# Two score banks and four projection banks in PSUM while attention runs beside projections

### What is the reference?

```python
z = x @ w_in                                # q, k, v | pool | gates
q, k = apply_rope(heads(z_q)), apply_rope(heads(z_k))
y_attn = moba_attention(q, k, v)            # own block (causal) + top 3 of the past blocks of 256
y_pool = multiscale_pool(u_pool, w_pool, pool_scale)
mix = (g_attn * (y_attn @ w_branch_attn) + g_pool * (y_pool @ w_branch_pool)) @ w_out
x = layer_norm(ALPHA * x + mix, ln1_g, ln1_b)
x = layer_norm(ALPHA * x + conv_ffn(x), ln2_g, ln2_b)
```

### Which lines change?

One bank, `ps[2]`, moves from the rotation of the scores to the rotation of the projection tiles, for the time in which attention runs. Scores rotate through two banks instead of three, and projection tiles through four instead of three. Nothing else is changed.

```diff
@@ proj()
         for r in range(4):
             yield from v_tile(0, r)
-        GEN[:] = ps[5:]
+        GEN[:] = [ps[2]] + ps[5:]
         next(late)
@@ build_program()
-    SBK = [ps[0], ps[1], ps[2]]
+    SBK = [ps[0], ps[1]]
     ACC = [ps[3], ps[4]]
     LAG = 5
@@ attn()
-            sb = SBK[i % 3]
+            sb = SBK[i % 2]
```

### Where does the old version spend its time?

One profiled execution on the slowest core, in us unless ns is written; L12 is line 12 of the kernel. 1 busy time (PEld: TensorE's weight loads), 2 busy tenths in 40 slices (PEclk: granted clock), 3 DMA queues, 4 the chain that ended last, 5 costly groups with the idle time before them and its releaser, 6 DMA issues.

```text
span 964.7 us, 16930 instructions; the slowest of 8 cores (961.0 to 964.7 us)
## 1 busy us (share of the span) xinstructions
PE 931.1 (97%) x5014; PEld 475.5 (49%) x5014; DVE 586.1 (61%) x1055; ACT 459.1 (48%) x839; POOL 227.5 (24%) x233
## 2 busy tenths in 40 slices
PE   4998998999999999999999999999999999999996
PEld 1454554666666654444444444444444444444443
DVE  6949754663433343665478787862877666664756
ACT  2275576777777742346445655551004555553000
POOL 5634544411111112545123232210000000000000
PEclk9999999999999999999999999999999999999999
DMA  8963100431213258574465744597325544540221
GB/s 138 186 130 59 54 1 24 82 74 37 56 34 60 46 126 143 142 171 114 131 131 138 153 115 88 113 219 139 132 88 148 93 86 68 85 69 1 104 93 66
DMA packets 30970, 94.95 MB, mean 98 GB/s; under 512 B 4880, under 2 KB 8336, under 8 KB 30240
## 3 DMA queue, kind: packets, MB, share of 16 engines
q0 software_dynamic: 12688, 52.70, 32.4%
q1 hardware_dynamic: 18192, 41.17, 13.1%
HBM read 125.11 MB, written 16.78 MB: 147 GB/s over the span
## 4 chain that ended last, share of the span: by engine, by line
PE 92%; DVE 3%; issue 2%; DMA 1%; ACT 1%; POOL 1%; DVEq 0%; ACTq 0%; POOLq 0%
PE ps L419 91%; DMA xT<-xT 1%; PE ps L423 1%; POOL P L439 1%; DVE hT L439 0%; DVE t L439 0%; ACT cbuf L436 0%; DVE row L452 0%; DVE cbuf L452 0%; DVE PT L859 0%; ACT abuf L436 0%; DVE row L439 0%; ACT PT L436 0%; ACT gbuf L436 0%; DVE PLt L452 0%
## 5 line engine op out<-in xcount | busy, mean ns | idle before, releaser
L419 PE MATMUL ps<-x1T,wgu 128*128 128x512 bf16 x1408 | 310.9, 379 | 3.8 <-DVE hT L439 2.1
L419 PEld LDWEIGHTS ps<-x1T,wgu 128*128 128x128 bf16 x1408 | 137.2, 98 | 170.8 <-issue 7.7
L452 DVE SCALAR_TENSOR_TENSOR cbuf<-abuf,small,cbuf 128x512 f32<-128x512 f32 x176 | 145.4, 827 | 100.0 <-ACT cbuf L436 90.0
L436 ACT ACTIVATE PT<-ps 128x512 bf16<-128x512 f32 (+1 forms) x288 | 154.1, 572 | 85.2 <-PE ps L419 76.7
L419 PE MATMUL ps<-xT,wm 128*128 128x512 bf16 x512 | 126.2, 379 | 0.0
L419 PE MATMUL ps<-PT,Vp 128*128 128x256 bf16 (+1 forms) x584 | 106.3, 265 | 4.4 <-DVE PT L859 4.3
L419 PE MATMUL ps<-q,k 72*128 72x256 bf16 x576 | 107.2, 267 | 0.2
L436 ACT ACTIVATE abuf<-ps 128x512 f32<-128x512 f32 x88 | 52.3, 595 | 109.8 <-PE ps L419 109.8
L410 POOL DMA_DIRECT2D wgu<-wgu x44 | 23.9, 544 | 292.4 <-PE ps L419 292.1
L439 POOL TENSOR_TENSOR mix<-m,m 128x512 bf16<-128x512 f32 x32 | 41.6, 1298 | 176.0 <-DVE m L452 171.6
L419 PE MATMUL ps<-wdb,hT 128*128 128x512 bf16 (+1 forms) x363 | 80.6, 373 | 0.0
(11 more groups left out here) (111 smaller groups left out, 1036.3 us busy)
## 6 DMA issues: line engine op xcount, KB each, us to landing
wgu<-wgu POOLq DMA_DIRECT2D x44, 512.0 KB, 6.1
wm<-wm POOLq DMA_DIRECT2D x16, 768.0 KB, 8.8
xres<-x SPq DMA_DIRECT2D x16, 512.0 KB, 4.5
x1s<-row SPq DMA_DIRECT2D x16, 512.0 KB, 3.0
row<-x1s SPq DMA_DIRECT2D x16, 512.0 KB, 9.6
out<-row SPq DMA_DIRECT2D x32, 256.0 KB, 2.0
wda<-wd POOLq DMA_DIRECT2D x5, 512.0 KB, 8.5
wdb<-wd POOLq DMA_DIRECT2D x3, 768.0 KB, 21.5
```

The costliest lines, as they stand in the source:

```text
L419: S.op("pe", lambda e: e.matmul(out, lhsT, rhs, start=start, stop=stop), reads=[lhsT, rhs], writes=[out])
L436: S.op("act", lambda e: e.activation(out=out, in_=in_, func=func, **kw), reads=rd, writes=[out])
L452: S.op(eng, lambda e: e.scalar_tensor_tensor(out=out, in0=in0, scalar=scalar, in1=in1, op0=op0, op1=op1), reads=rd, writes=[out])
```

### How fast was the old version?

| | before |
|---|---|
| median of 3 runs | 965.54 us (965.23 to 967.13) |
| profiled execution, its own time | 966.26 us |
| its span, slowest core | 964.7 us |
| spans of the 8 cores | 961.0 to 964.7 us |
| TensorE matmul busy | 931.1 us, 97% |
| VectorE busy | 586.1 us, 61% |
| ScalarE busy | 459.1 us, 48% |
| GpSimd busy | 227.5 us, 24% |

### Faster or slower?

The kernel needs nearly the same time, 0.44% less.

The change makes the kernel faster by a little under half a per cent: 961.79 us (median of 8 runs) against 965.62 us for the kernel before, a ratio of 0.9956 with a 95% interval of 0.9947 to 0.9966. Medians of times count every run, while ratios and spans of cores leave the disturbed runs out (of the change one in eight, 1119.52 us, without which its median is 961.62 us). In the profiled execution (its own time 963.09 us) the slowest core spans 961.5 us where it spanned 964.7 us; the eight cores run from 957.4 to 961.5 us. The working instructions and their order are the same on every engine in the two traces; the 30 instructions fewer (16900 against 16930) are semaphore instructions. So all of the difference lies in waits and in the clock.

What follows compares the result with a forecast made beforehand. TensorE was taken to bound the stretch where attention runs beside the projections. The terms -2.5 - 0.3 - 1.2 + 0.2 = -3.8 us took 965.5 to about 961.7 us, range 959.3 to 965.0 us.

Steps and rivals of the forecast that it cites:

- The long wait: Projection tile at 158.10 us: with four banks it takes an empty one, and its 2.5 us wait goes whole.
- The wait near 82 us: 1.0 us bank wait where VectorE works without a break: most comes back as mask waits, 0.3 us counted as won.
- The clock: Stretch of lower granted clock behind the long wait: of a 1.7 us shortfall, about 1.2 us comes back.
- New waits on scores: Scores beside attention: a score bank must be emptied one score earlier; 0.2 us charged for scattered delays.
- The way to the other side: ScalarE lags at 32 gate evictions beside attention: 6.4 us lost against 2.8 us won, about 969 us; slower given 0.05.

### Why was the prediction right?

The prediction was 961.7 us and the kernel took 961.79 us. The main cause of the gain is one wait, outright: a pooling tile of chunk 3 (the last, as chunks count from 0) took the projection bank that VectorE was still emptying of rotary products, and TensorE stood still for 2.51 us, after which seven of eight cores of the profiled execution ran at a lower clock for some microseconds (0.83 on average from 155 to 165 us, 1.00 on all eight after the change). With the fourth bank in the rotation that tile finds an empty bank. The row biases, which carry the choice of past blocks, are transposed into a bank of the same rotation. With these transposes put ahead of the key pair and no bank moved, the tile finds an empty bank too, the wait is gone, and the median span of a core fell from 963.0 to 959.4 us, where the change brings 959.2 us. By the time of the slowest core that kernel took 963.18 us, 0.9971 of the kernel before against 0.9956 for the change; the two intervals overlap, and why it gained less there is open.

- **The long wait, 2.5 us, goes whole.** Right: the tile starts with no wait, 1.85 us before the rotary product that held it. With the change undone from the key pair ahead of that tile on, the wait was back (2.34 us) and the time was 965.56 us against 966.02 us before; the undoing itself added a wait of 1.10 us.
- **The wait near 82 us gives only 0.3 us.** Right: 0.98 us on the bank became 0.69 us on the causal mask at 88 us, 0.29 us won. VectorE was busy there for 9.2 of the 10 us from 80 to 90 us, so a tile that no longer waited for it left the next reader of its work to wait.
- **The clock gives back 1.2 us.** Right in kind, a little small. Two cores of the kernel before, one with the low clock and one without, differ by 1.68 us over the same instructions (11.45 and 9.77 us); seven of eight cores had the low clock, and none after the change. The whole shortfall of granted clock read from the two slices of 5 us, 1.7 us, was the better figure.
- **New waits on scores cost 0.2 us.** The size was too small and the place was wrong. The profile lists no wait of a score of the changed kernel for a bank; by the start times two scores behind the first of chunk 2 come 0.15 and 0.25 us late (168.34 and 170.28 us), each right behind the exponential that empties its bank, yet from the first to the fifth score of this chunk it takes no longer than before (4.03 against 4.19 us). What came instead is a wait of 0.48 us, 0.65 us counted from one score to the next beside the usual 1.30 us: the first score of chunk 2 came 2.81 us sooner (166.74 against 169.55 us), while the DMAs with its row biases, behind the keys in SyncE's queue, were issued only 0.48 us sooner (164.66 against 165.14 us). Removing a wait uncovered the one behind it; with the transposes put earlier these DMAs went out at 154.75 us, and that score waited for nothing.
- **The way to the other side, ScalarE lagging by over two scores, did not come about.** With two score banks alone the ratio was 1.0007 (0.9997 to 1.0017), and one score waited 0.62 us, behind the key means on ScalarE. In the dense stretch with the merge, after 200 us, no wait of a score is listed.

The sum with measured terms is -2.51 - 0.29 - 1.68 + 0.65 = -3.83 us. On the two profiled cores the same stretch, from the first scores (53.52 us before, 54.50 us after) to the first score of chunk 2, became 3.79 us shorter. Both cores also had a spell of lower clock between 115 and 125 us (0.76 and 0.90 in its two slices before, 0.82 and 0.84 after), which the change doesn't touch and which falls out of the difference. The medians differ by 3.83 us and the ratio gives 4.2 us, with an interval of 3.3 to 5.1 us, so the agreement to the last digit is chance. That the prediction fell so close rests in part on two small errors, 0.5 us in the clock and 0.45 us in the new waits, that cancel.

### What carries over to other kernels?

A bank count that looks like a trade between two streams can be a matter of one tile: follow the rotation to the tile that waits, and see which short tiles took the banks between; reordering one of them may do as much as another bank. Price the wait with the clock stretch behind it, read from a core that kept its clock. And ask of each wait that is removed what lands next: here VectorE's queue took back two thirds of one wait, and a DMA's landing took 0.65 us of the other.

### What did the runs show of the hardware?

The same wait of 2.3 to 2.5 us was followed by the lower clock on some cores and not on others of the same execution: between 155 and 165 us on 16 of 24 core traces in the three kernels that have the wait, on none of 24 in the three that don't. DMAs of row biases, 8 KB each, held their first reader until 2.07 to 2.26 us after the issue of the first, on all 16 cores of two kernels, and the profile named ScalarE for these waits. In the changed kernel the first scores waited between 0.4 and 1.6 us on the eight cores for a DMA (q<-hst) that no edit touched, so single spans should be compared with that spread in mind.
